# Moving a recurrence and its products into the next pass of a mixer, and interleaving tile turns with a gate block

### Which function is being tuned?

```python
h = rmsnorm(x, norm1_g)
z = einsum('bsd,de->bse', h, w_in)            # 1024 -> 1536
zx, zg, zp = z[..., :512], z[..., 512:1024], z[..., 1024:]
xc = causal_dwconv(zx)                        # 4 taps
r, i = sigmoid(xc @ wa + ba), sigmoid(xc @ wx + bx)     # 8 heads of 64
a = exp(-8 * r * softplus(-lam))
h_t = a_t * h_(t-1) + sqrt(1 - a_t**2) * i * xc         # scan over the sequence
lru_out = h_t * gelu(zg)
pool_out = (windowed means of zp (2, 4, 8, 16) - zp) @ pool_w * pool_scale
x = x + concat(lru_out, pool_out) @ w_out
u = rmsnorm(x, norm2_g) @ ffn_up              # 1024 -> 6144
uc = causal_dwconv(u)                         # 3 taps
x = x + (gelu(uc[..., :3072]) * uc[..., 3072:]) @ ffn_down
y = rmsnorm(x, final_g)
```

### What was edited?

- VectorE: `recurrence(k-1)` moves from the end of pass k-1 to pass k, behind its taps and casts and ahead of the norms of `n1[2:]`. The last segment's stays in its own pass.
- GpSimd: `mix(k-1)` follows it, and now stands behind the half sums of pass k and ahead of its squares. The half sums use a scratch of their own from segment 1 on, where they used a2, which the recurrence needs longer.
- TensorE, passes 1 to 4: the first turn of the next tiles stands ahead of zp, and the second left-over turn of norm 2 behind the gate products; the square and the norm of that tile move into the next pass with it. ScalarE and the bank order follow.
- TensorE, pass 0: the turns of the first two next tiles stand between the chunks of zg, ahead of the gate products, and all turns ahead of the pool products. ScalarE takes the squares of these tiles earlier.
- DMA: tiles 4 to 7 of x are asked for once all of w_in has landed (before: once its zp part had), and w_out after the sums of squares of tiles 4 and 5 (before: during the first four tiles).

```diff
@@ TensorE (the numbering of the banks has the same order)
                     for i in range(4):
                         w_in_mm(k, i)
+                    if k == 0:
+                        for c in P_ORD:
+                            w_in_mm(k, 4 + c)
+                        w_in_mm(k, 8)
+                        w_in_mm(k, 9)
+                        n1_turn(n1[0])
+                        w_in_mm(k, 10)
+                        n1_turn(n1[1])
+                        w_in_mm(k, 11)
+                        gates_mm(k)
+                        n1_turn(n1[2])
+                        n1_turn(n1[3])
+                        for c in P_ORD:
+                            pool_mm(k, c)
+                        continue
+                    for j in n1[:1]:
+                        n1_turn(j)
+                    for c in P_ORD[:2]:
+                        w_in_mm(k, 4 + c)
                     for j in left[:1]:
                         n2_turn(j)
-                    for c in P_ORD[:2]:
+                    for c in P_ORD[2:]:
                         w_in_mm(k, 4 + c)
+                    for j in n1[1:2]:
+                        n1_turn(j)
+                    for c in P_ORD:
+                        pool_mm(k, c)
+                    gates_mm(k)
                     for j in left[1:]:
                         n2_turn(j)
...
+                    for j in n1[2:3]:
+                        n1_turn(j)
+                    for i in range(8, 12):
+                        w_in_mm(k, i)
+                    w_out_mm(k - 1, o[0])
...
@@ GpSimd
+                    for j in left[1:]:
+                        rstd2(j)
                     half_sums(k)
                     if k == 0:
...
+                        rstd1(n1[0])
+                        rstd1(n1[1])
+                        e.dma_start(out=w_out_bf, in_=w_out_v[:, :, :]).then_inc(s["in_wout"], 16)
                     if k == NSEG - 1:
                         state_terms()
-                    for j in (n1 if k == 0 else n1[2:]):
+                    for j in n1[2:]:
                         rstd1(j)
+                    if k > 0:
+                        for c in range(4):
+                            mix(k - 1, c)
                     for c in range(4):
                         q.wait_ge(s["a_exp"], 4 * k + c + 1)
...
-                    for c in range(4):
-                        mix(k, c)
+                for c in range(4):
+                    mix(NSEG - 1, c)
@@ half_sums
-                            dst = zsum[:, c - 1, :] if i == TREE_N[c] - 1 else a2[i]
+                            half = a2[i] if k == 0 else arena[:, zxs_at + 512 * i:zxs_at + 512 * i + 512]
+                            dst = zsum[:, c - 1, :] if i == TREE_N[c] - 1 else half
@@ VectorE
                     else:
+                        for j in left[1:]:
+                            n2_xn(j)
+                        recurrence(k - 1, (0, 1))
+                        recurrence(k - 1, (2, 3))
                         for j in n1[2:]:
                             n1_xn(j)
-                        f1(k, range(4))
-                    for j in o[:2]:
-                        x1_add(j)
-                    for j in o[:1]:
-                        n2_xn(j)
-                    recurrence(k, (0, 1))
-                    for j in o[2:3]:
-                        x1_add(j)
-                    for j in o[1:2]:
-                        n2_xn(j)
-                    recurrence(k, (2, 3))
...
+                        f1(k)
+                        x1_add(o[0])
+                        x1_add(o[1])
+                        n2_xn(o[0])
+                        if k == NSEG - 1:
+                            recurrence(k, (0, 1))
+                        x1_add(o[2])
+                        n2_xn(o[1])
+                        if k == NSEG - 1:
+                            recurrence(k, (2, 3))
...
@@ SyncE
-                q.wait_ge(s["in_win1"], 16)
+                q.wait_ge(s["in_win2"], 16)
                 for j in N1_OF[1]:
                     load_xa(j)
```

More of the change, by code:

```diff
@@ L212, in number_zp, with number_zg @@
             use_bank(("win", k, 4 + c), "a_zp", 4 * k + P_AT[c] + 1)
-    def number_zg(k):
-        for c in range(4):
+    def number_zg(k, cs):
+        for c in cs:
             use_bank(("win", k, 8 + c), "a_gz", 4 * k + c + 1)
@@ L244, in build_program @@
         number_zx(k)
+        if k == 0:
+            number_zp(k, P_ORD)
+            number_zg(k, (0, 1))
+            number_n1(n1[0])
+            number_zg(k, (2,))
+            number_n1(n1[1])
+            number_zg(k, (3,))
+            number_gates(k)
+            number_n1(n1[2])
+            number_n1(n1[3])
+            number_pool(k)
+            continue
+        for j in n1[:1]:
+            number_n1(j)
+        number_zp(k, P_ORD[:2])
         for j in left[:1]:
             number_n2(j)
-        number_zp(k, P_ORD[:2])
+        number_zp(k, P_ORD[2:])
+        for j in n1[1:2]:
+            number_n1(j)
+        number_pool(k)
+        number_gates(k)
         for j in left[1:]:
             number_n2(j)
[L250 to L270, removed]
-        for j in o[:1]:
[L272 to L279, removed]
+        for j in n1[2:3]:
+            number_n1(j)
+        number_zg(k, range(4))
+        number_wout(o[0])
+        for j in n1[3:]:
+            number_n1(j)
+        number_wout(o[1])
+        number_wout(o[2])
+        number_n2(o[0])
         if len(o) == 4:
@@ L475, in _ @@
                 e.dma_start(out=stlc.rearrange("p a b c -> p (a b c)"), in_=stlc_d[:, :]).then_inc(s["in_stlc"], 16)
-                q.wait_ge(s["in_win0"], 16)
+                q.wait_ge(s["in_win1"], 16)
                 e.dma_start(out=stpool.rearrange("p a b c -> p (a b c)"), in_=stpool_d[:, :]).then_inc(s["in_stpool"], 16)
-                q.wait_ge(s["in_win1"], 16)
+                q.wait_ge(s["in_win2"], 16)
                 for j in N1_OF[1]:
@@ L482, in _ @@
                 e.dma_start(out=sth.rearrange("p a b -> p (a b)"), in_=sth_d[:, :]).then_inc(s["in_sth"], 16)
-                q.wait_ge(s["in_win2"], 16)
                 e.dma_start(out=g2r, in_=g2r_d[:, :]).then_inc(s["in_g2"], 16)
@@ L570, in _ @@
                 rstd1(2)
-                e.dma_start(out=w_out_bf, in_=w_out_v[:, :, :]).then_inc(s["in_wout"], 16)
                 rstd1(3)
@@ L603, in half_sums @@
                             q.wait_ge(s["pe_pool"], 4 * (k - 1) + P_AT[c] + 1)
-                            q.wait_ge(s["p_mix"], 4 * (k - 1) + 2)
-                            q.wait_ge(s["v_oh"], 4 * (k - 1) + 2)
+                            q.wait_ge(s["p_olc"], 4)
+                            q.wait_ge(s["v_stap"], 12)
+                            q.wait_ge(s["pe_pool"], 4)
                         else:
@@ L629, in state_terms @@
                     q.wait_ge(s["in_stffn"], 16)
+                    q.wait_ge(s["p_tree"], 6 * NSEG)
                     w0 = vecs[:, V_FCW:V_FCW + 48].unsqueeze(2).to_broadcast([128, 48, NS])
@@ L647, in _ @@
                     o = O_OF[k - 1] if k > 0 else ()
+                    left = left_of(k)
                     L = seg_len(k)
@@ L675, in _ @@
                         e.tensor_tensor(out=a2[c][:, 0:L], in0=tr[c][:, 0:L], in1=tr[c][:, 0:L], op=ALU.mult).then_inc(s["p_a2"], 1)
-                    for j in o:
+                    for j in (o[:-1] if k < NSEG - 1 else o):
                         rstd2(j)
@@ L909, in _ @@
+                    w_out_mm(k - 1, o[0])
+                    for j in n1[3:]:
+                        n1_turn(j)
+                    w_out_mm(k - 1, o[1])
+                    w_out_mm(k - 1, o[2])
+                    n2_turn(o[0])
                     if len(o) == 4:
@@ L1001, in zp_out @@
                     if k == 0:
-                        q.wait_ge(s["p_set"], 4)
                         act(zps[:, c, :, 15:15 + LS], as3(bk[:, Lp:Lp + NSAMP]), AF.Copy)
@@ L1014, in gz_out, with gates @@
                     act(gz[c][:, 0:L], bank_of(("win", k, 8 + c))[:, 0:L], AF.Gelu_apprx_tanh).then_inc(s["a_gz"], 1)
-                def gates(k, cs):
+                def gates(k):
                     L = seg_len(k)
                     q.wait_ge(s["v_der"], 2)
-                    for c in cs:
+                    for c in range(4):
                         q.wait_ge(s["pe_gate"], 8 * k + 2 * c + 1)
@@ L1077, in _ @@
                         conv_id(k, c)
[L1078 to L1093, removed]
                     if k == 0:
-                        for c in range(4):
-                            gz_out(k, c)
+                        for c in P_ORD:
+                            zp_out(k, c)
                         n1_sq(n1[0])
                         n1_sq(n1[1])
-                        gates(k, (0, 1))
+                        gz_out(k, 0)
+                        gz_out(k, 1)
                         n1_out(n1[0])
                         n1_sq(n1[2])
+                        gz_out(k, 2)
```

(72 more changed lines are left out.)

### What did one profiled run look like?

One profiled execution on the slowest core, in us unless ns is written; L12 is line 12 of the kernel. 1 busy time (PEld: TensorE's weight loads), 2 busy tenths in 40 slices (PEclk: granted clock), 3 DMA queues, 4 the chain that ended last, 5 costly groups with the idle time before them and its releaser, 6 DMA issues.

```text
span 843.9 us, 11937 instructions; the slowest of 8 cores (841.1 to 843.9 us)
## 1 busy us (share of the span) xinstructions
PE 742.4 (88%) x3898; PEld 376.9 (45%) x3898; DVE 501.3 (59%) x760; ACT 394.7 (47%) x643; POOL 305.1 (36%) x316
## 2 busy tenths in 40 slices
PE   1786488595977888999999999999999999999996
PEld 1243244243444444555555555555555444444442
DVE  3464828649283766888788888878888314222222
ACT  4269186584855645555565555555555211111111
POOL 6054523627247522445344344434443401000000
PEclk9899699798997999999999999999999999999998
DMA  9993115213059422651463344134303955333331
GB/s 188 167 253 115 50 51 150 76 32 119 26 150 155 134 75 57 76 64 21 67 75 31 46 50 52 12 39 51 40 11 51 180 115 169 108 106 105 104 101 50
DMA packets 49757, 74.34 MB, mean 88 GB/s; under 512 B 4256, under 2 KB 34336, under 8 KB 49696
## 3 DMA queue, kind: packets, MB, share of 16 engines
q0 software_dynamic: 35728, 24.42, 23.3%
q1 hardware_dynamic: 13968, 49.17, 19.1%
HBM read 78.66 MB, written 19.32 MB: 116 GB/s over the span
## 4 chain that ended last, share of the span: by engine, by line
PE 74%; DVE 6%; issue 6%; ACT 6%; DMA 4%; POOL 3%; DVEq 0%; POOLq 0%; ACTq 0%; SPq 0%
PE ps L856 31%; PE ps L934 21%; PE ps L850 9%; PE ps L787 7%; ACT sb_arena L955 3%; DMA sb_arena<-w_in 3%; DVE sb_arena L1268 2%; ACT L955 2%; PE ps L836 2%; POOL sb_stats L555 1%; PE ps L816 1%; PE ps L766 1%; DVE sb_arena L1199 1%; DVE sb_arena L1216 1%; PE ps L798 1%
## 5 line engine op out<-in xcount | busy, mean ns | idle before, releaser
L1347 DVE SCALAR_TENSOR_TENSOR sb_arena<-ps,sb_vecs,sb_arena 128x832 f32<-128x832 f32 (+4 forms) x384 | 284.9, 773 | 72.9 <-ACT sb_arena L955 62.9
L856 PE MATMUL ps<-sb_H,sb_xa 128*128 128x418 bf16 (+1 forms) x1536 | 276.6, 341 | 3.9 <-DVE sb_arena L1347 2.2
L955 ACT ACTIVATE sb_arena<-ps,sb_vecs 128x832 f32<-128x832 f32 (+6 forms) x184 | 161.6, 892 | 166.3 <-PE ps L856 137.9
L856 PEld LDWEIGHTS ps<-sb_H,sb_xa 128*128 128x128 bf16 x1536 | 150.5, 98 | 126.8 <-issue 5.8
L642 POOL TENSOR_TENSOR sb_arena<-sb_arena 128x832 bf16<-128x832 f32 (+1 forms) x72 | 124.2, 1724 | 208.0 <-ACT sb_arena L955 177.9
L955 ACT ACTIVATE sb_arena<-sb_arena 128x832 f32<-128x832 f32 (+5 forms) x126 | 102.9, 831 | 184.5 <-DVE sb_arena L1402 157.2
L787 PE MATMUL ps<-sb_H,sb_arena 128*128 128x448 bf16 (+4 forms) x480 | 106.8, 386 | 17.6 <-DVE sb_arena L1216 6.1
L553 POOL TENSOR_SCALAR sb_stats<-sb_stats 128x1 f32<-128x1 f32 x51 | 16.6, 326 | 232.8 <-ACT sb_arena L955 231.8
L850 PE MATMUL ps<-sb_H,sb_xa 128*128 128x512 bf16 x384 | 86.8, 379 | 0.0
L787 PEld LDWEIGHTS ps<-sb_H,sb_arena 128*128 128x128 bf16 x480 | 50.3, 107 | 69.5 <-issue 36.8
L934 PE MATMUL ps<-sb_arena 128*128 128x512 bf16 x340 | 78.9, 379 | 0.0
(11 more groups left out here) (86 smaller groups left out, 613.9 us busy)
## 6 DMA issues: line engine op xcount, KB each, us to landing
sb_xa<-ffn_up POOLq DMA_DIRECT2D x24, 512.0 KB, 11.4
x1s<-sb_arena SPq DMA_DIRECT2D x17, 512.0 KB, 5.6
sb_arena<-x1s SPq DMA_DIRECT2D x17, 512.0 KB, 5.4
y<-sb_arena SPq DMA_DIRECT2D x17, 512.0 KB, 3.8
sb_xa<-xp SPq DMA_DIRECT2D x16, 512.0 KB, 9.1
sb_arena<-xp SPq DMA_DIRECT2D x16, 512.0 KB, 5.0
sb_arena<-ffn_down POOLq DMA_DIRECT2D x5, 512.0 KB, 15.4
sb_arena<-w_in POOLq DMA_DIRECT2D x2, 1024.0 KB, 29.7
```

The costliest lines, as they stand in the source:

```text
L856: ins = e.matmul(bk[:, SLOT_AT + n0 * i:SLOT_AT + n0 * i + UP_N[i]], lhsT=wt[:, kc, :], rhs=H[:, kc, c0 + n0 * i:c0 + n0 * i + UP_N[i]], s ...
L955: return e.activation(out=out, in_=in_, func=func, **kw)
L1347: e.scalar_tensor_tensor(out=o_, in0=i_, scalar=vcol(V_FCW, a * 48 + ch), in1=o_, op0=ALU.mult, op1=ALU.add).then_inc(s["v_ut"], 1)
```

### How long did it take before?

| | |
|---|---|
| median of 3 runs | 846.7 us (846.25 to 847.12) |
| profiled execution | 845.54 us, span of its slowest core 843.9 us |
| TensorE busy | 742.4 us (88%) |
| VectorE busy | 501.3 us (59%) |
| ScalarE busy | 394.7 us (47%) |
| GpSimd busy | 305.1 us (36%) |
| chain that ended last | PE 74%, DVE 6%, issue 6%, ACT 6%, DMA 4%, POOL 3% |

### What was predicted before the run?

VectorE was taken to set the mixer's pace, though TensorE has the most work there. Gains of 7 + 7 + 6 + 3 less 2 made 21 us off 846.7, so 825.5 us, range 816 to 837.

### What happened to the run time?

Change in run time: +0.41%.

The changed kernel takes 850.18 us (median of 5 runs, 848.14 to 851.42) against 846.58 us before; the ratio is 1.0041, 95% interval 1.0025 to 1.0056. It is 3.6 us slower, not 21 us faster. One wait in the last pass takes away the gain of the passes in front of it, which was 11.5 of the 18 us forecast up to there, and the ConvFFN behind it is 1.6 us longer on most cores. Executions in which the cores of one die ran at a lower clock (920 us and more, three on record) are left out of every time given here.

What follows compares the result with a forecast made beforehand.

Steps and rivals of the forecast that it cites:

- the 18 us forecast up to there: Mixer passes before the last: 7 us each from passes 2 and 3, 6 from pass 1, less 2 for pass 0.
- the last pass "gives perhaps 3": Last mixer pass, with no tiles to norm but more GpSimd work ahead of its scans: a gain of perhaps 3 us.
- the size of passes 1 and 2: Gains: about 6 us of pass 1's 13.9 us wait, its third turn being delayed; 7 us in pass 2.
- The path named for it: Pass 2 to the third turn: taps 13, cast and norm 16, recurrence 24, norm 25 us, instead of 32.9.
- Pass 3: Fourth mixer pass, counted from pass 0: forecast to give back 7 us, of a wait for the taps or a tile.
- Pass 0, booked as a loss of 2: First mixer pass: about 2 us lost, as tiles are asked for later and gate products wait for their turns.
- a way to lose: Mixer: early turns wait some 10 us for tiles, scans delay tanh, root, w_out; about 851 us; slower 0.04.
- the ConvFFN, which was forecast to stay as it was: The part from 300 us on, behind the mixer: claimed to stay unchanged.

### Why was the prediction wrong?

**The cause of the outcome.** The change did move the taps off the scans, and the last mixer pass began 11.5 us earlier (227.9 us against 239.5, median of the cores). All of it and a little more went in that pass: TensorE stood 16.7 to 20.5 us, depending on the core, at the first w_out product, so that the pass took 54.8 us instead of 42.5. That product needs `mix`, GpSimd's multiplication of scan and gelu gate, of segment 3. Moved into the next pass, `mix` stands on GpSimd behind the state terms of the ConvFFN's convolution, and those waited 17.2 us for their load, which came at 261 us. With these terms put behind `mix` and the squares the kernel took 836.0 us against 850.2; with only their load issued one pass earlier, 836.1 us. Either edit alone takes away the loss, so the loss needs both: a late load, and `mix` queued behind the work that needs it.

**Why the load came late.** Once `mix` had left the end of its pass, GpSimd reached the start of pass 4 early and asked for 2 MB of ffn_up at 229.8 us, in the midst of the x1 stores; before, it did so at 253.8, after they were done. One store took 5.2 us, the next 14.5 us beside these loads and the one after it 7.9, and SyncE, which waits for each store, could issue the state's load only at 255.7 us, 25 us into the pass (before: at 253.9, 13 us into it). With the ffn_up loads moved behind the terms the two stores took 5.2 and 6.1 us, the load went out at 243.8 and the kernel took 841.4 us. So the collision is at least 9 of the 14 us; in that run issuing the loads, 3.6 us of GpSimd's time, itself stood ahead of `mix`. The Trainium skill (DMA: Bandwidth & Descriptors, section Queues, rings and completion order) has it that each DMA engine takes turns between the queue rows that have work for it; the stores' 14.5 us beside GpSimd's loads agree with that.

**The step that failed first: the last pass "gives perhaps 3".** It was mis-signed: the pass lost 12.3 us. Nor were the 3 us there without the wait: with the load issued early the pass took 42.2 us, 0.3 less than before. The prediction named "more GpSimd work ahead of its scans" but costed none of it, and did not follow what that work waits for. The rows to ask were GpSimd's and SyncE's of pass 4: they show that the state's load was issued at 253.9 us, only 9 us ahead of its use at 263.1, and took 7.5 us to land. A product moved behind that use takes over its wait, and 9 us of slack can't stand if the pass starts 11 us earlier while the load does not.

**The second step: the size of passes 1 and 2.** Forecast were 6 and 7 us; measured 1.3 and 2.1 (64.0 against 65.3 us, 50.3 against 52.4). The third turn in pass 2 had come 32.9 us after the first zx product; it was to come after 25 us and came after 30.3. The path named for it (taps, casts, a norm, recurrence, the norm) was the right one; each term was too small. VectorE's timeline of that pass, kernel after (L1221 taps, L1241 casts, L1204 norm 2, L1255 and L1273 recurrence with its scans, L1193 the norms of the third and fourth tile):

```profile
141.20 7.19 DVE L1221 SCALAR_TENSOR_TENSOR sb_arena<-ps,sb_vecs,sb_arena 128x448 f32<-128x448 f32 x12
148.31 3.13 DVE L1241 CAST sb_arena<-sb_arena 128x448 bf16<-128x448 f32 x4
151.36 1.27 DVE L1204 SCALAR_TENSOR_TENSOR sb_arena<-sb_arena,sb_stats 128x1024 bf16<-128x1024 f32 x1
...
156.47 2.60 DVE L1255 SCALAR_TENSOR_TENSOR sb_arena<-sb_arena 128x448 f32<-128x448 f32 x2
...
160.40 2.00 DVE L1273 TENSOR_TENSOR_SCAN sb_arena<-sb_arena 128x448 f32<-128x448 f32 x1
...
162.63 3.40 DVE L1193 SCALAR_TENSOR_TENSOR sb_arena<-sb_xa,sb_stats,sb_arena 128x1024 bf16<-128x1024 f32 x2
```

Counted from the first zx product, the taps end at 13.7 us (forecast 13), the casts and the norm at 17.9 (16), the recurrence at 28.0 (24), the third tile's norm at 29.7 (25), and the turn starts at 30.3. Of the 5.3 us too much, the casts take 1.8 more than in the same pass before (3.1 for 1.3), the recurrence 2.3 more (10.1 for 7.8), a norm 0.4 more (1.7 for 1.3). GpSimd runs rstds and `mix` beside the recurrence here; before, `mix` ran beside a norm and the taps. Half sums run beside the casts in both kernels, so they alone don't explain the longer casts, and no run does. In pass 1 the third turn came 41.4 us after the first zx product, as late as before (41.6): the deferred recurrence of the first segment, 13.8 us, stood between the casts and its norm. That the norm's place was the limit is shown: with the norms of the third and fourth tile ahead of the recurrence passes 1 and 2 took 57.4 and 46.7 us, and the kernel 839.5 us.

**What was right.** Pass 3 has no third turn to wait for, and gave 7.5 us where 7 were forecast. Pass 0, booked as a loss of 2, was even: put back as it was, the kernel takes 850.5 us. The prediction also named a way to lose, for about 851 us: early turns of pass 0 that wait for late tiles, and scans that hold back tanh, root and w_out by all that the taps gain. It has the number by luck: the early turn of pass 0 did wait 9.8 us for its tile, but pass 1 began no later (68.4 us against 69.0), and the first four passes still gained 11.5 us.

**The sum.** By starts of pass: 0.6 (pass 0) + 1.3 + 2.1 + 7.5 - 12.3 is -0.8 us at the start of the ConvFFN (282.8 against 281.9). Then the ConvFFN, which was forecast to stay as it was, is 1.6 us longer on seven of the eight cores (562.4 to 562.8 us from its first product to the end, 560.8 to 561.6 before); on the eighth it took 560.9. What differs is one block of 16 matmuls around 318 us: it took 3.6 us on every core before and on that eighth core, and 5.2 to 5.3 us on the other seven, where the granted clock during it was 0.68 and not 1.00 (read on cores 0, 2 and 5; before on cores 0, 5 and 7). TensorE had just waited 1.2 and 2.7 us in both kernels. The longer ConvFFN also shows on most cores with the norms ahead of the recurrence, where the wait in pass 4 stayed, and on most with both repairs, where it was gone, so it doesn't need the wait; its cause stays open. Together that is 2.4 us; the mean over the cores of the profiled executions moved by 2.3 (842.8 to 845.1 us) and the slowest core by 3.6 (843.9 to 847.5). No trace shows where the rest of the 3.6 us went.

With both repairs, the early load and the norms ahead of the recurrence, the kernel takes 826.9 us (ratio 0.9772), within 1.5 us of what was forecast for the change as it stood. So near a hit is partly luck, since it is a different order with other shares: passes 1 to 4 gained 7.7, 5.5, 7.4 and 0.3 us, where 6, 7, 7 and 3 were forecast.

### What carries over to other kernels?

When a product is moved from the end of one stage into the next, read what stands ahead of it in its new place on its own engine, and when the loads behind that work are issued: an in-order engine hands every wait in front of it on to the critical product. A stage that starts earlier needs its loads earlier too; loads whose issue hung on the old order (here 2 MB asked for as soon as GpSimd got there, and a state behind a row of stores) move on their own, into each other's way, or stay where they were. Put a deferrable block behind the short operations that other engines wait for (here two norms, worth 10.7 us when put ahead of it).

### What did the runs show of the hardware?

- A store of 512 KB took 14.5 us when 2 MB of another queue's loads had just been issued, and 5.2 us once those were moved.
- VectorE's and GpSimd's operations were often longer where both worked in SBUF: on VectorE a pair of products of 448 columns took 2.60 us beside `mix` and 1.15 without, a scan 2.00 and 1.14, four casts 3.13 beside the half sums; on GpSimd the four state terms took 8.3 us beside the scans and 6.3 alone. The Trainium skill (SBUF — State Buffer, section SBUF: two separate sides) says that the two share a port pair, which a GpSimd operation, or a VectorE one with two SBUF inputs or in a two-port mode, holds for a whole instruction while the other waits. The longer spans on both engines agree with it; no run isolated it, and before the change four casts took 1.28 us, also with half sums running beside them, so not every overlap costs.
- In the wait of pass 4 TensorE ran nothing from 255 to 270 us on the slowest core, the mean granted clock there was 0.62, and the first matmuls after it ran at the lower of its two levels, 1.2 GHz: four of 512 columns started within 1.7 us at 273.8, against 0.86 us at 2.4 GHz from 276.5. With the three before them and the four after them that is some 1.6 us on top of the wait.
